# Three places of 96 slots and two of 32 among the experts, and a router fed from normalised rows that are modulated on their way out of PSUM

## What was changed

Two things are changed together.

The places: three of 96 slots (`BIG_AT` = 5, 12, 19) instead of four, and two of 32 (`SMALL_AT` = 1, 25), which take the two smallest of the sorted experts. A place of 32 runs one group only (`small_block`): half of the gate and up matmuls, and a down product that spreads its 32 slots over all four quarters of the array, two for each half of the columns. VectorE makes its gates anew in that form. The overflow table learns of the small places (three operations more, one more step of the loop). The hardware loops are cut at these places.

The router: `fscale`, `fshift` and `modulated` go. VectorE only multiplies `x` with the inverse root into `h`. Shift and scale are turned instead: 24 small matmuls (`modT2`, with a selector `cond_sel` of ten columns that VectorE makes ahead of the output projection) put them on the partitions, `ffn_cols`. TensorE turns the normalised rows (`nT`, six jobs), and the copy out of PSUM multiplies and adds: ScalarE for three of the four prompt jobs, VectorE for the fourth and the two of the sample. The modulated rows that the gather reads are made by turning `hT` back (`back`, six jobs, copied by ScalarE). The `gf` job moves ahead of the turns, the ranks move to a fixed bank (`YB`) between the turns back, and the table of the square root is loaded early by a square root whose result is not used. `route_hot` and its neighbours move to the place of `mod_parts` and `gates`.

The core of the diff:

```diff
-BIG_AT = (5, 12, 19, 26)
+BIG_AT = (5, 12, 19)
...
+SMALL_AT = (1, 25)
+N_SMALL = len(SMALL_AT)
...
-N_OVER = -(-(NT * P - MAIN) // MAIN)
+N_OVER = -(-(NT * P - SUB) // MAIN)
...
-    small = [p for p in range(1, NE - 1) if p not in BIG_AT]
-    rank_at[small] = 1 + N_BIG + np.arange(len(small))
+    rank_at[list(SMALL_AT)] = NE - 2 - np.arange(N_SMALL)
+    others = [p for p in range(1, NE - 1) if p not in BIG_AT + SMALL_AT]
+    rank_at[others] = 1 + N_BIG + np.arange(len(others))
...
-    late += [(("f" + w, k, f), "v") for k in range(2) for f in range(2) for w in ("scale", "shift")]
-    late += [(("fT", t, g), "a") for t in range(NT) for g in range(2)]
+    late += [(("modT2",), "a")] + [(("gf", k, f), "a") for k in range(2) for f in range(2)]
+    late += [(("nT", p), "a" if p < 3 else "v") for p in (4, 5, 0, 1, 2, 3)]
     late += [(("logitT",), "a")] + [(("logit",), "v")]
-    late += [(("gf", k, f), "a") for k in range(2) for f in range(2)] + [(("rank",), "v")]
+    late += [(("back", t, g), "a") for t in range(NT) for g in range(2)]
...
+        a.wait_ge(S["x1_ready"], 2 * NT)
+        nc.scalar.activation(stat[:, 62:63], stat[:, 6:7], ACT.Sqrt)
...
-        for t in range(NT):
-            for g in range(2):
-                filled(a, "fT", t, g)
-                empty(("fT", t, g), hT[:, 4 * g:4 * g + 4, t * P:(t + 1) * P],
-                      bank("fT", t, g).rearrange("p (k n) -> p k n", k=4))
...
+        filled(a, "modT2")
+        empty(("modT2",), ffn_cols, bank("modT2")[:, 0:2 * 4 * 20].rearrange("p (w k n) -> p w k n", w=2, k=4))
...
+        emptied(a, "modT2")
+        for p in range(3):
+            filled(a, "nT", p)
+            for m in range(2):
+                shift, scale = ffn_mod(2 * p + m, 0, 1)
+                ins = nc.scalar.activation(hT[:, 2 * p + m, 0:SEQ], bank("nT", p)[:, m * SEQ:(m + 1) * SEQ], ACT.Identity,
+                                           bias=shift, scale=scale)
+            ins.then_inc(S["a_emptied"], 1)
...
+        for t in range(NT):
+            for g in range(2):
+                filled(a, "back", t, g)
+                empty(("back", t, g), h[:, t, g * 512:(g + 1) * 512], bank("back", t, g))
...
-        def modulated(pre_, inv0):
...
-                        last = nc.vector.scalar_tensor_tensor(h[:, t, cols], x[:, t, cols], stat[:, inv0 + t:inv0 + t + 1],
-                                                              bank(pre_ + "scale", k, f), ALU.mult, ALU.mult)
...
+        v.wait_ge(S["consts_cast"], 2)
+        step(nc.vector.memset(cond_sel[:, :, :, :], 0.0))
+        for w, chunk, strip in ((0, 0, 2), (0, 1, 3), (1, 0, 0), (1, 1, 1)):
+            r = slice(32 * strip, 32 * strip + 32)
+            nc.vector.tensor_copy(cond_sel[r, w, chunk, 0:1], kind_sel[r, 0, 0:1])
+            last = nc.vector.tensor_copy(cond_sel[r, w, chunk, 1:1 + NB_DEC], kind_sel[r, 1, 0:P:Q_DEC])
+        last.then_inc(S["cond_ready"], 1)
...
-        modulated("f", 45)
-        v.wait_ge(S["v_emptied"], ordinal[("fshift", 1, 1)])
+        for t in (2, 0, 1):
+            nc.vector.tensor_scalar(h[:, t, :], x[:, t, :], stat[:, 45 + t:46 + t], None, ALU.mult).then_inc(S["x_normed"], 1)
+        emptied(v, "modT2")
+        for f in range(2):
+            filled(v, "nT", 4 + f)
+            out = hT[:, 4 * f:4 * f + 4, SEQ:SEQ + P].rearrange("p k (b q) -> p k b q", b=NB_DEC)
+            src = bank("nT", 4 + f).rearrange("p (k b q) -> p k b q", k=4, b=NB_DEC)
+            shift, scale = (ffn_cols[:, w, :, 10 * f + 1:10 * f + 1 + NB_DEC].unsqueeze(3).to_broadcast([P, 4, NB_DEC, Q_DEC])
+                            for w in range(2))
+            step(nc.vector.tensor_tensor(out, src, scale, ALU.mult))
+            nc.vector.tensor_tensor(out, out, shift, ALU.add).then_inc(S["v_emptied"], 1)
+        filled(v, "nT", 3)
+        for m in range(2):
+            shift, scale = ffn_mod(6 + m, 0, 1)
+            last = nc.vector.tensor_scalar(hT[:, 6 + m, 0:SEQ], bank("nT", 3)[:, m * SEQ:(m + 1) * SEQ], scale, shift, ALU.mult, ALU.add)
+        last.then_inc(S["v_emptied"], 1)
...
+        step(nc.vector.tensor_scalar(over, rank, NE - 1.5 - N_SMALL, None, ALU.is_gt))
+        step(nc.vector.scalar_tensor_tensor(over, rank, NE - 1.5, over, ALU.is_lt, ALU.mult))
+        step(nc.vector.scalar_tensor_tensor(big, over, float(SUB - MAIN), big, ALU.mult, ALU.add))
...
+        def small_block(i):
+            for t in range(NT):
+                last = nc.vector.tensor_scalar(gate_of[:, t, :].rearrange("p (s n) -> p s n", s=4),
+                                               slot_ids[:, 1, 0:SUB].unsqueeze(1).to_broadcast([P, 4, SUB]), pos_at[:, t, i:i + 1],
+                                               gate_at[:, t, i:i + 1], ALU.is_equal, ALU.mult)
+            last.then_inc(S["small_gates"], 1)
+            expert_block(i)
...
+        pe.wait_ge(S["cond_ready"], 1)
+        out = open_job("modT2")
+        for w in range(2):
+            for k in range(4):
+                for part in range(3):
+                    ins = nc.tensor.matmul(out[:, (4 * w + k) * 20:(4 * w + k + 1) * 20], mod_parts[:, w, part, k * P:(k + 1) * P],
+                                           cond_sel[:, w, :, :].rearrange("p a b -> p (a b)"), start=(part == 0), stop=(part == 2))
+        close(ins)
...
-            spread([("f" + w, k, f) for f in range(2) for w in ("scale", "shift")], (8, 6, 9, 7), k)
...
+            spread([("gf", k, f) for f in range(2)], (10, 11), k)
+        pe.wait_ge(S["x_normed"], NT + 1)
+        for f in range(2):
+            out = open_job("nT", 4 + f)
+            for k in range(4):
+                kt = 4 * f + k
+                ins = turn(out[:, k * P:(k + 1) * P], h[:, 2, kt * P:(kt + 1) * P])
+            close(ins)
+        pe.wait_ge(S["x_normed"], NT + 3)
+        for p in range(4):
+            out = open_job("nT", p)
+            for m in range(2):
+                kt = 2 * p + m
+                for t in range(NP_T):
+                    ins = turn(out[:, m * SEQ + t * P:m * SEQ + (t + 1) * P], h[:, t, kt * P:(kt + 1) * P])
+            close(ins)
+        emptied(pe, "nT", 2)
+        emptied(pe, "nT", 3)
...
+        def turn_back(t):
+            for g in range(2):
+                out = open_job("back", t, g)
+                for k in range(4):
+                    ins = turn(out[:, k * P:(k + 1) * P], hT[:, 4 * g + k, t * P:(t + 1) * P])
+                close(ins)
+        turn_back(0)
+        turn_back(1)
         pe.wait_ge(S["picked_ready"], 1)
-        out = open_job("rank")
...
-                ins = nc.tensor.matmul(out[:, t * NE:(t + 1) * NE], before[:, 1 if s < t else 0, :], chosen[:, s, :],
+                ins = nc.tensor.matmul(ps[:, YB, t * NE:(t + 1) * NE], before[:, 1 if s < t else 0, :], chosen[:, s, :],
                                        start=(s == 0), stop=(s == min(t, NT - 1)))
...
+        ins.then_inc(S["rank_filled"], 1)
+        turn_back(2)
...
-        def more_down_products(n, out):
+        def narrow_down_products(n, g, out):
...
+        def small_block(i, s):
+            pe.wait_ge(S["block_ready"], i + 1)
+            bias_products((0,))
+            pe.wait_ge(S["xT_ready"], i + 1)
+            for n in range(8):
+                unit_here_moe(i, n)
+                gate_up_products(i, n, (0,)).then_inc(S["unit_used"], 1)
+                if n < NT:
+                    combine(i - 1, n)
+                elif n == 4:
+                    pe.wait_ge(S["z_added"], i * NT)
+                    pe.wait_ge(S["small_gates"], s + 1)
+                    turn_gates(gate_of).then_inc(S["slots_turned"], 1)
+            for n in range(8, MOE_UNITS):
+                if n == 10:
+                    gather_next(i)
+                unit_here_moe(i, n)
+                if n in (8, 10):
+                    pe.wait_ge(S["actT_ready"], i * 2 + (n - 8) // 2 + 1)
+                narrow_down_products(n, 0, ps[:, YB, :]).then_inc(S["unit_used"], 1)
...
-        emptied(pe, "logitT")
+        emptied(pe, "back", 0, 1)
...
-        emptied(pe, "logit")
+        emptied(pe, "back", NT - 1, 1)
```

## The computation

```python
def ffn_sublayer(x, shift, scale, gate, g_norm, w_router, b_router, w_gate_up, b_gate_up, w_down, b_down):
    h = modulate(rms_norm(x, g_norm), shift, scale).reshape(B * S, D)
    y = moe_ffn(h, w_router, b_router, w_gate_up, b_gate_up, w_down, b_down).reshape(B, S, D)
    return x + gate * y
# in moe_ffn
    logits = (h @ w_router + b_router).astype(jnp.float32)
    top_val, top_idx = lax.top_k(logits, TOP_K)          # 4 of 32 experts
    gate = jax.nn.softmax(top_val, axis=-1)
    ...
    gu = h[tok] @ w_gate_up[e] + b_gate_up[e]            # 1024 -> 2048
    return clamped_swiglu(gu) @ w_down[e] + b_down[e]    # 1024 -> 1024
```

## Baseline

| | us |
|---|---|
| median of 3 runs (1296.19 to 1296.58) | 1296.44 |
| profiled execution, its time | 1297.41 |
| its span, first to last instruction | 1295.6 |
| last residual add before the router (ends) | 300.3 |
| first unit of the first expert (starts) | 330.4 |
| last unit of the last expert (starts) | 1276.35 |
| TensorE busy, share of the span | 1209.8, 93% |
| VectorE busy | 512.9, 40% |
| ScalarE busy | 188.2, 15% |
| moved from HBM | 456.11 MB, 355 GB/s over the span |

### Its profile

One profiled execution on the slowest core, in us unless ns is written; L12 is line 12 of the kernel. 1 busy time (PEld: TensorE's weight loads), 2 busy tenths in 40 slices (PEclk: granted clock), 3 DMA queues, 4 the chain that ended last, 5 costly groups with the idle time before them and its releaser, 6 DMA issues.

```text
span 1295.6 us, 35386 instructions
## 1 busy us (share of the span) xinstructions
PE 1209.8 (93%) x15244; PEld 657.7 (51%) x15244; DVE 512.9 (40%) x1164; ACT 188.2 (15%) x502; POOL 72.6 (6%) x120
## 2 busy tenths in 40 slices
PE   4799899997999999999999999999999999999994
PEld 1696666684444444444445444444444444444441
DVE  0113355444443434443434333444343433433446
ACT  2123444403200001000001000000000000000002
POOL 2006022160000000000000000000000000000000
PEclk9899799997999999999999999999999999999997
DMA  9935287471699999999999999999999999999993
GB/s 318 341 104 196 75 296 267 142 258 56 249 393 421 423 420 420 401 419 423 422 422 418 421 420 421 422 422 421 420 419 421 422 422 422 419 421 419 421 422 155
DMA packets 77794, 459.66 MB, mean 355 GB/s; under 512 B 9124, under 2 KB 10804, under 8 KB 27712
## 3 DMA queue, kind: packets, MB, share of 16 engines
q1 hardware_dynamic: 69552, 437.98, 83.2%
q0 software_dynamic: 5072, 13.60, 3.2%
q10 hardware_dynamic: 3088, 6.84, 1.6%
HBM read 456.11 MB, written 3.19 MB: 355 GB/s over the span
## 4 chain that ended last, share of the span: by engine, by line
PE 76%; DVE 9%; DMA 7%; issue 3%; ACT 2%; DVEq 0%; SPq 0%; ACTq 0%
PE ps L1842 34%; PE ps L1857 8%; PE ps L1824 7%; DMA more_ring<-in_moe_w 6%; PE ps L1889 5%; PE ps L1557 5%; PE ps L1770 3%; PE ps L1519 3%; DVE gate_of L1335 2%; PE ps L1726 1%; PE ps L1502 1%; DVE lin L1354 1%; DVE sig L1351 1%; ACT sig L900 1%; DVE glu L1348 1%
## 5 line engine op out<-in xcount | busy, mean ns | idle before, releaser
L1842 PE MATMUL ps<-ring,xT 128*32 128x256 f32 x6528 | 385.2, 381 | 0.8 <-DVE xT L1269 0.8
L1842 PEld LDWEIGHTS ps<-ring,xT 128*32 128x32 f32 x6528 | 197.7, 110 | 154.7 <-issue 40.6
L1857 PE MATMUL ps<-more_ring,aT 128*32 128x512 f32 x2048 | 233.8, 592 | 4.2 <-DMA more_ring<-in_moe_w 4.2
L1392 DVE TENSOR_TENSOR acc<-acc,ps 128x1024 f32<-128x1024 f32 x93 | 113.5, 1221 | 141.1 <-PE ps L1889 141.1
L1857 PEld LDWEIGHTS ps<-more_ring,aT 128*32 128x32 f32 x2048 | 66.2, 110 | 132.6 <-issue 116.2
L1842 PE MATMUL ps<-more_ring,xT 128*32 128x256 f32 x2176 | 124.8, 379 | 1.8 <-DMA more_ring<-in_moe_w 1.8
L1824 PE MATMUL ps<-hq,token_of 128*32 128x256 f32 x1632 | 97.7, 387 | 15.3 <-DVE gate_of L1335 15.2
L900 ACT ACTIVATE sig<-glu 128x256 f32<-128x256 f32 x72 | 29.2, 405 | 496.7 <-DVE glu L1348 496.7
L1348 DVE TENSOR_SCALAR glu<-ps 128x256 f32<-128x256 f32 x72 | 29.2, 406 | 176.0 <-PE ps L1842 176.0
L1842 PEld LDWEIGHTS ps<-more_ring,xT 128*32 128x32 f32 x2176 | 69.7, 110 | 50.1 <-DMA more_ring<-in_moe_w 3.4
L1824 PEld LDWEIGHTS ps<-hq,token_of 128*32 128x32 f32 x1632 | 50.9, 111 | 75.8 <-DVE gate_of L1335 39.5
(11 more groups left out here) (306 smaller groups left out, 983.6 us busy)
## 6 DMA issues: line engine op xcount, KB each, us to landing
ring<-in_moe_w SPq DMA_DIRECT2D x192, 1024.0 KB, 16.9
more_ring<-in_moe_w SPq DMA_DIRECT2D x192, 1024.0 KB, 18.4
ring<-in_ada_w SPq DMA_DIRECT2D x24, 1024.0 KB, 6.7
ring<-in_in_w SPq DMA_DIRECT2D x6, 960.0 KB, 13.6
latT<-in_cache_lat_t POOLq DMA_DIRECT2D x8, 512.0 KB, 3.8
lat<-in_cache_lat POOLq DMA_DIRECT2D x8, 512.0 KB, 4.3
ring<-in_out_w SPq DMA_DIRECT2D x4, 1024.0 KB, 5.7
x<-in_x_in ACTq DMA_DIRECT2D x3, 512.0 KB, 13.9
```

What stands on the lines that cost most here:

```text
L1392: nc.vector.tensor_tensor(acc[:, t, :], acc[:, t, :], z_pair(t), ALU.add).then_inc(S["z_added"], 1)
L1842: ins = nc.tensor.matmul(out.rearrange("p (a n) -> p a n", a=8), xT[:, g, 2 * j + k, :], w[:, k, :, q, :], start=False, stop=(j == 3 and k ...
L1857: ins = nc.tensor.matmul(out[q * SUB:(q + 1) * SUB, :], a_of(kt0 + k, g), w[:, k, c, :], start=(n == 8 and k == 0), stop=(n == 11 and k == 1))
```

## Timing with the edit

The edit saved 0.71% of the run time.

The changed kernel took 1287.64 us (median of four runs, 1286.6 to 1288.51) beside 1296.51 for the kernel before; the ratio is 0.9929 with a 95% interval of 0.9916 to 0.9941. Once more, beside the last experiments, it took 1287.3 us (1286.7 to 1288.21), ratio 0.9928. It is faster by 8.9 us where 4.8 were forecast: 1287.64 lies inside the range (1285.0 to 1296.2), but near the time of a rival (1287.1), not near the forecast (1291.6). The profiled execution took 1288.51 us, its span is 1286.6.

The account below looks back on a forecast made before the run. The prediction took the expert stage to be bound by the weight stream, which starts when the serial router is done. Its terms, -5.2 + 0.86 - 0.5 = -4.8 us from 1296.44, gave 1291.6 us, range 1285.0 to 1296.2.

Parts of the forecast that it names:

- the first rival: Router: the clock never falls, so turns and logits run at about half the price; total -9.3, 1287.1 us, chance 0.18.
- a first unit near 325: Sign of being right: the first expert unit starts near 325, where it started at 330.44 before.
- a last unit 4 to 5 us earlier: Sign of being right, end of the expert stage: the last unit starts 4 to 5 us earlier.
- The bound: Expert stage: bound by the stream of weight loads, 2.48 us per 1 MB unit, although the chain names TensorE.
- Square root: Router, before the root: the table load moves to the sixth residual add, where ScalarE is idle; gain 1.28 us.
- From rows to the logits: Router, normalised rows to logits: modulation rides on emptying the turns; logits' matmul at 310.2 instead of 314.86, gain 4.65 us.
- The clock in this stage: Router: low clock back to full by the gather, which gains 2.3 us more; 5.2 taken for the first unit.
- Turning back: Router, logits to gather: 24 turns back delay the ranks 0.4 us; of the 4.65 us gained, 2.5 are left.
- The table of overflow: First expert block: four more VectorE steps before the overflow matmul, 0 to 0.86 us longer; 0.86 taken.
- Places: Expert blocks at places 1, 25, 26: less TensorE work pays only where the queue ran dry; 0.5 us gained.
- The rival on the slower side: Last block loses the clock, units take 3.86 instead of 1.93 us: 8.8 us, 1300.4 us, chance 0.08.

Follow-up runs that it names:

- the eleven units: Changed kernel with unit 11 of each expert's weights neither loaded nor multiplied, so eleven units instead of twelve: 1209.19 us.
- the pair of runs without turning back: Changed kernel without the 24 turns back and their copies, 1290.75 us; the same with 24 turns into unread banks, still without copies, 1286.94 us.
- the moved overflow table: Changed kernel with the overflow matmul and the two tables' matmuls after the first block's fourth unit instead of the third: median 1291.02 us, in two groups.
- the combined kernel: Changed kernel with twelve unused matmuls ahead of the first turns and the overflow table's matmuls behind the first block's fourth unit: 1288.21 us.
- The filler alone: Changed kernel with twelve matmuls whose result is not used in TensorE's gap before the turns: 1286.21 us, ratio 0.9919.
- the repeated run of the moved overflow table: Changed kernel with the overflow table's matmuls one unit later, run once more for a trace of a longer execution: this execution took 1286.07 us.

## Afterwards

### Why the prediction was right, and where it was not

The direction, the bound and the range held; the size did not, 8.9 us instead of 4.8. That the time came within 0.6 us of the first rival's 1287.1 is luck: the condition of that rival did not hold. Of the signs, a first unit near 325 and a last unit 4 to 5 us earlier failed on the good side (321.40, and 9.0 us). By the prediction's own steps:

- **The bound.** Right: the eleven units show it, and the waits for loads fit it.
- **Square root.** Forecast -1.28; putting the load back costs 1.28 and, by turns that then all run at the low clock, 0.5 more. The Trainium skill, "ScalarE: Activation LUTs", section "What ACT_TABLE_LOAD costs", adds a drain of about 1.38 us; no row here shows one, since the first turn behind the projection's end comes 5.63 us later with the load and 4.35 without, 1.28 apart.
- **From rows to the logits.** Forecast for the logits' matmul 310.2, measured 309.52.
- **The clock in this stage: the step that failed.** I took the low clock to last until just ahead of the gather, since in the earlier trace rows it ends only within it. It ended shortly after 308, ahead of the logits. The size is seen by places on the path. Up to the logits' matmul the path is 5.0 us shorter (forecast 4.65), up to the ranks 7.0 (forecast 4.27), up to the gather 6.4 (forecast 2.5), up to the first unit 8.7 (taken: 5.2). Most of the error thus arises between logits and ranks, 2.4 us: the logits' matmul takes 1.50 us instead of 2.79, the folding matmul 0.83 instead of 1.46, and the sixteen turns 1.95 where I had 3.6 and so let them hold up the ranks by 0.4. Another 1.1 arise up to the gather (eight turns 1.07 instead of 1.8, bias products 0.62 instead of 1.04). The gather's own 2.3 us had been booked rightly. The first rival named the right consequence (1287.1 us) by a wrong cause: the clock did fall.
- **Turning back.** Forecast to eat 2.1 of 4.65 us. Sixteen turns fit into VectorE's choice of the experts: the ranks wait 1.32 us for `chosen` behind them. The eight others cost 0.6 us, 2.13 from ranks to gather instead of 1.51. And the turns keep the clock, as the pair of runs without turning back shows.
- **The table of overflow.** Forecast +0.86. The first block is 21.42, 21.43 and 21.43 us in the three profiles with the old table and 22.32 to 22.34 in the six with the new one, all twelve units and the full clock: +0.90. The wait is 1.04 instead of 0.15, as forecast.
- **Places.** Forecast -0.5, from bounds of 0 to 3.7. The stream takes 924.49, 924.74 and 925.37 us with the old places and 922.22 to 923.65 in the ten profiles with the new ones; the means, 924.87 and 922.88, differ by 2.0. I had taken the value near the wrong end: the dry slice 17, which I had priced at 1.5 us, came back (401 to 403 GB/s with the old places, 419 or 420 with the new ones). Slice 12 I misread: it begins at 356.3, the first block ends at 364.8, and of the three dips in that slice (266, 303 and 303 GB/s in the 2 us from 358, 364 and 370) two reach behind it.
- **The rival on the slower side,** a last block at the low clock, didn't occur in any profile: the last units take 1.92 or 1.93 us. The block of 32 slots at place 25 does lose the clock, as told below, but not on the path.

The kernel's start, which I took as a witness for the clock, is a weak one. The windows of granted clock, in the columns of the earlier trace rows, show 1.00 there from the first microsecond, also while its turns take the 0.22 us that elsewhere go with 0.5:

```profile
28.00:32.00 4.00, 4.00 (x22) 3.54 (x24) 0.00 (x0) 0.00 (x0) 0.00 (x0) 1.00 1.05 388
```

There only the durations speak for a low clock, against its row, and why the two differ stays open.

The sum by measured terms: -8.7 for the path (table load included), +0.9, -2.0, in all -9.8, beside -8.9 by the medians. In the two profiles alone it closes: the projection ends 0.3 earlier, the path is 8.7 shorter, the first block 0.9 longer, the stream 0.8 shorter, and the spans differ by 9.0. The halves as separate runs don't add up so well: 1289.79 - 1296.5 = -6.7 and -0.2 us give -6.9. In the profile of the new places alone the account closes too: the projection ends 2.0 later, the path is 3.1 shorter, the first block 0.9 longer, the stream 1.4 shorter, and it took 1.6 us less than the profiled execution before. So more than half of the 3.6 us that it gained was lost ahead of the router, in a part that its edit doesn't touch, and whose end scatters by 3.2 us over all profiles (298.2 to 301.4). Whether this holds for the other executions, and so why the new places alone gain nothing in the median, stays open.

Open as well is the second group of times of the moved overflow table. Its mean clock is 0.971 to 0.974 instead of 0.979 to 0.982; a low clock in the first block, as the combined kernel shows it with 4.9 us and the kernel without turning back with 1.6, would be in line with it, but no execution of that group left a profile. The filler alone has the lowest median, 1286.21 us, but its interval overlaps that of the changed kernel, and the gain seen on its path is about one microsecond.

### What to carry to other kernels

Where a serial stage feeds a stream, look up the granted clock of each stretch first, and price every matmul of the stage at both levels: here the same gather cost 5.09 or 2.80 us. By the forecast's own terms, an estimate, the new instructions at the old clock were worth 2.5 us up to the gather; the path up to the first unit became 8.7 shorter, and most of the rest is the clock's. TensorE work that lies in a gap where TensorE would wait for another engine can be better than free; taking it out made this kernel slower. In a stage bound by loads, look for what less work on TensorE can give where the row of GB/s dips: here the stream got the priced 1.5 us and some more, 2.0 in the mean of the profiles.

### What the runs showed of the hardware

The clock can come back during turns alone: after, TensorE did nothing but turns from 304.78 until shortly after 308, when the clock rose, and in the filled kernel all 24 ran at 2.4 GHz. Clearest is the repeated run of the moved overflow table: 24 turns from 303.26 to 307.43, the clock at 0.50 in the window from 304 to 306 and at 0.99 in the next. The Trainium skill, "TensorE: Matmul & The Clock Gate", section "Part 4: PE-mode transpose", has it that the full clock does not engage for transposes; it measures bf16, and these turns are fp32. These rows speak against it as a rule for them, though in the kernel before the clock did stay low through twenty turns and long after.

A clock that falls is no matter of gaps alone: in the combined kernel it fell at 332, where the rows show TensorE busy through the two windows ahead, and the stream paid 4.9 us. In the place of 32 slots at 25 it falls in the changed kernel too, and the loads go on at 422 GB/s, since TensorE waits for them there anyway:

```profile
1070.00:1072.00 2.00, 2.00 (x19) 0.88 (x11) 0.61 (x2) 0.00 (x0) 0.00 (x0) 0.50 1.04 422
```

```profile
1079.58 1.86 PE L1936 MATMUL ps<-more_ring,aT 128*32 128x512 f32 x8 [1.42 <-DMA more_ring<-in_moe_w]
```
